# Last lower half of `w_down` in two parts of 256 columns, each combined and finished by itself; the second half of the second gate spread ahead of the last up product; two changes at the second normalisation

**Trace summary.** How to read it: one execution, slowest core, us unless ns; L and a number is a source line. 1 busy time by engine, 2 the same in 40 slices (tenths; PEclk the granted TensorE clock), 3 DMA queues, 4 the chain that set the end, 5 groups by cost and what they waited for, 6 DMA issues and landing times.

```text
span 647.7 us, 11025 instructions
## 1 busy us (share of the span) xinstructions
PE 581.7 (90%) x4524; PEld 406.3 (63%) x4524; DVE 212.6 (33%) x473; ACT 167.6 (26%) x302; POOL 30.7 (5%) x76
## 2 busy tenths in 40 slices
PE   0789999999899999989999999687999999998584
PEld 0478777788767676656575766355566667674252
DVE  0286777788832212011222221020121212121104
ACT  3164626672622121112121212000112121211101
POOL 1250220010100000000000000000000000000001
PEclk9969999999999999999999999788999999998888
DMA  8999599989999999999999999999999999999992
GB/s 325 385 333 385 178 378 392 409 306 395 422 386 369 364 422 407 421 421 420 420 421 420 421 422 419 421 421 420 421 422 419 420 421 421 421 421 419 421 379 106
DMA packets 49287, 252.56 MB, mean 390 GB/s; under 512 B 5816, under 2 KB 9024, under 8 KB 24912
## 3 DMA queue, kind: packets, MB, share of 16 engines
q1 hardware_dynamic: 47008, 246.50, 93.9%
q0 software_dynamic: 1840, 4.21, 2.1%
q10 hardware_dynamic: 384, 1.08, 0.4%
HBM read 250.06 MB, written 1.72 MB: 389 GB/s over the span
## 4 chain that ended last, share of the span: by engine, by line
PE 65%; DMA 25%; ACT 3%; SPq 3%; DVE 3%; issue 1%; ACTq 0%; DVEq 0%
PE bank L1209 22%; PE bank L1251 11%; DMA spare<-in_w_up 6%; PE bank L1180 6%; PE bank L1225 6%; DMA xn<-in_w_up 4%; DMA gb<-in_w_down 4%; DMA ring<-in_w_up 4%; PE bank L809 3%; DMA ring<-in_w_mod 2%; PE bank L855 2%; PE bank L859 2%; PE bank L851 2%; SPq L597 2%; DMA ring<-in_w_down 2%; DMA xt<-in_x_sample 1%
## 5 line engine op out<-in xcount | busy, mean ns | idle before, releaser
L1209 PE MATMUL bank<-ring,xe 128*64 128x256 f32 (+1 forms) x1680 | 179.8, 399 | 24.3 <-DMA ring<-in_w_up 10.1
L1209 PEld LDWEIGHTS bank<-ring,xe 128*64 128x64 f32 (+1 forms) x1680 | 118.3, 131 | 80.9 <-issue 46.4
L1251 PE MATMUL bank<-ring,actT 128*64 128x512 f32 (+1 forms) x400 | 87.5, 616 | 4.5 <-DVE actT L2189 2.1
L2187 DVE TENSOR_TENSOR act_e<-bank,sil 128x256 f32<-128x256 f32 x26 | 11.0, 425 | 188.2 <-ACT sil L1624 188.2
L2198 DVE SCALAR_TENSOR_TENSOR ylo<-bank,gslot,yhi 128x512 fp32r<-128x512 f32 x52 | 39.0, 751 | 86.9 <-ACT yhi L1632 86.9
L1632 ACT ACTIVATE yhi<-bank,gslot 128x512 fp32r<-128x512 f32 x52 | 35.8, 688 | 122.5 <-PE bank L1251 122.5
L1624 ACT ACTIVATE sil<-bank 128x256 f32<-128x256 f32 x26 | 10.0, 385 | 193.7 <-PE bank L1209 193.7
L1251 PEld LDWEIGHTS bank<-ring,actT 128*64 128x64 f32 (+1 forms) x400 | 25.4, 130 | 41.3 <-issue 40.7
L1180 PE MATMUL bank<-pone,hhi 128*128 128x256 f32 x200 | 50.0, 288 | 0.0
L1180 PE MATMUL bank<-pone,hlo 128*128 128x256 f32 x200 | 48.9, 282 | 0.0
L1225 PE MATMUL bank<-yhi,ptone 128*128 128x512 f32 x104 | 44.0, 423 | 1.7 <-DVE ylo L2198 1.7
(11 more groups left out here) (348 smaller groups left out, 767.5 us busy)
## 6 DMA issues: line engine op xcount, KB each, us to landing
ring<-in_w_gate SPq DMA_DIRECT2D x55, 1024.0 KB, 24.1
ring<-in_w_up SPq DMA_DIRECT2D x50, 1024.0 KB, 25.9
ring<-in_w_down SPq DMA_DIRECT2D x46, 1024.0 KB, 25.9
ring<-in_w_mod SPq DMA_DIRECT2D x12, 2048.0 KB, 13.2
ring<-in_w_in SPq DMA_DIRECT2D x5, 2048.0 KB, 16.3
gb<-in_w_down SPq DMA_DIRECT2D x7, 1024.0 KB, 26.0
gb<-in_w_up SPq DMA_DIRECT2D x5, 1024.0 KB, 21.3
xn<-in_w_gate SPq DMA_DIRECT2D x5, 1024.0 KB, 17.3
```

The costliest lines, as they stand in the source:

```text
L1209: ins = mm(bank[6][j * w:(j + 1) * w, part * FE:(part + 1) * FE], xe[:, k, slots], weights[:, k, :], start=(k == 0), stop=(k == KD - 1))
L1251: ins = mm(bank[4 + h][j * w:(j + 1) * w, :], actT[:, f, j * w:(j + 1) * w], weights[:, f, 512 * h:512 * h + 512], start=(f == 0), stop=(f ...
```

**Timings so far.**

| | before |
|---|---|
| time, median of 3 runs | 651.4 us (650.36 to 651.47) |
| profiled execution | 649.47 us, its span 647.7 us |
| TensorE matmul busy | 581.7 us (90% of the span) |
| VectorE, ScalarE, GpSimd busy | 212.6, 167.6, 30.7 us |
| DMA moved | 252.56 MB, mean 390 GB/s |
| chain that ended last | PE 65%, DMA 25%, ACT 3%, DVE 3% |
| `ylo` on VectorE (L2198), 128x512 | 52 times, mean 751 ns |
| last scaling on VectorE (L2251 x2), both blocks, 128x512 | 1.29 us, from 640.50 us |
| last store issued (L643) | 643.11 us |

**Task.**

```python
def moe_ffn(h, router_w, router_bias, w_gate, w_up, w_down, ws_gate, ws_up, ws_down):
    ...
    # scores, groups, top 8 of 64 experts per token -> gate [tokens, experts]
    def expert_block(args):
        tb, gb = args
        a = jax.nn.silu(jnp.einsum('td,edf->tef', tb, w_gate)) * jnp.einsum('td,edf->tef', tb, w_up)
        return jnp.einsum('tef,efd->td', a * gb[..., None], w_down)
    ...
    shared = (jax.nn.silu(t @ ws_gate) * (t @ ws_up)) @ ws_down
    return (routed.reshape(n_tok, d) + shared).reshape(b, L, d)

def trunk_layer(x, mod, rope, ctx, params):
    ...
    sh1, sc1, g1, sh2, sc2, g2 = jnp.split(mod, 6, axis=-1)
    hn = rms_norm(x, norm1_w) * (1 + sc1) + sh1
    y, ctx_out = token_mixers(hn, rope, ctx, w_in, q_norm_w, k_norm_w, b_gates, m_norm_w, w_out)
    x = x + g1 * y
    hn = rms_norm(x, norm2_w) * (1 + sc2) + sh2
    x = x + g2 * moe_ffn(hn, router_w, router_bias, w_gate, w_up, w_down, ws_gate, ws_up, ws_down)
    return x, ctx_out
```

**Modification.**

`FINAL` splits the last step's columns into three parts, 512 to 1023, 256 to 511 and 0 to 255, where there were two halves. The loads of the last four `w_down` matrices become twelve (four of 512 columns, eight of 256). The last down product, `yhi`, `ylo`, the combine, the scaling, the residual and the store follow the three parts; the combine of parts 0 and 1 is issued behind the down product of part 1; part 2 has a PSUM bank of its own. In a combine of the last step both blocks take `yhi` first and `ylo` after. The lower half of the second gate is spread behind the upper one, between the last gate and up products. The last store of the sample block is issued by ScalarE. In the front part the last output half of the sample block is computed in two quarters of 256 columns, the residual of the half ahead of it is added by GpSimd, and one load of the mLSTM's maximum rows on GpSimd's queue is issued later.

```diff
-                    "y0_0:7 y0_1:3 y1_0:0 hm0:1 y1_1:4 hm1:2 nT:6 x2T0:5 x2T2:6 rt0:1")
+                    "y0_0:7 y0_1:3 y1_0:0 hm0:1 y1_1:4 y1b:1 hm1:2 nT:6 x2T0:5 x2T2:6 rt0:4")
...
-        G2_BANKS = ((7, 6), (4, 5))
+        G2_BANKS = ((7, 4), (4, 5))
+        FINAL = (slice(512, 1024), slice(256, 512), slice(0, 256))
+        FINAL_BANK = (5, 4, 7)
+        N_FINAL = len(FINAL)
+
+        def final_out(i):
+
+            return bank[FINAL_BANK[i]][:, FINAL[i].start % 512:FINAL[i].start % 512 + FINAL[i].stop - FINAL[i].start]
+
+        def final_y(y, i):
+
+            return y[:, :, :].rearrange("p n c -> p (n c)")[:, FINAL[i]]
+
+        def final_acc(s, i):
+
+            n = FINAL[i].start // 512
+            return bank[2 * s + n][:, FINAL[i].start - 512 * n:FINAL[i].stop - 512 * n]
 
         def weights_of(kind, par, part, j, unit, again):
...
             load_first(2)
-            product(sp, "y1_1")
+            product(sp, "y1b")
...
+            sp.wait_ge(x1_ready, 3)
+            sp.wait_ge(x1_pool, 1)
             load_first(NTILE + 2)
             product(sp, "x2T3")
...
 
-            def load_columns(g, e, h):
-
-                w = slice(512 * h, 512 * h + 512)
+            def load_columns(g, e, i):
+
+                w = FINAL[i]
                 ins = sp.dma_start(tile(PLACE[g]).rearrange("p (j n) -> p j n", j=JF)[:, :, w],
                                    down_dram[e].rearrange("p (j n) -> p j n", j=JF)[:, :, w])
-                ins.then_inc(last_columns if h == 1 else tile_loaded[PLACE[g]], 16)
+                ins.then_inc(last_columns[i] if i < 2 else tile_loaded[PLACE[g]], 16)
 
             def refill(unit, experts, first=0, end=NTILE):
...
             experts = experts_of(UNITS - 1)
             refill(UNITS - 1, experts, end=8)
             released(REPLACES[UNITS * NTILE - 1])
-            for h in (1, 0):
+            for i in range(N_FINAL):
                 for j in range(NSLOT):
-                    load_columns(UNITS * NTILE - NSLOT + j, experts[j], h)
+                    load_columns(UNITS * NTILE - NSLOT + j, experts[j], i)
 
             def refill_again(experts, n):
 
...
+                    sp.wait_ge(final_ready[s], N_FINAL * turn + i + 1)
+                    sp.dma_start(o["y_sample" if s else "y_prompt"][0][:, FINAL[i]], outb[:, s, FINAL[i]]).then_inc(out_done, 16)
 
             sp.wait_ge(cnt_ready, 1)
             cnt = sp.value_load(cint[0:1, 0:1], min_val=0, max_val=NST * P + CAP)
...
             pool.wait_ge(bm_stored, 32)
             load_max_rows(0)
-            load_max_rows(1)
             evacuated(pool, "rg1")
             for c in range(CT):
                 pool.dma_start(g1_dram[:, MW * c:MW * c + MW],
                                rsb[P // CT * c:P // CT * c + NST, MODS.index("g1"), :]).then_inc(g1_stored, 16)
             product(pool, "s1_3")
+            load_max_rows(1)
             pool.dma_start(mw[:, :], t["m_norm_w"][0].partition_broadcast(P)).then_inc(mw_loaded, 16)
...
             evacuated(pool, "nT")
             pool.dma_start(o["new_mlstm_n"][0, 0].rearrange("a h d -> (a h) d"), nst[:, :]).then_inc(state_out, 16)
 
-            pool.wait_ge(x1_ready, 4)
+            evacuated(pool, "y1_0")
+            pool.tensor_tensor(xt[:, 1, 0:512], xt[:, 1, 0:512], gb[:, 1, 0:512], ALU.add).then_inc(x1_pool, 1)
+            pool.wait_ge(x1_ready, 3)
...
-                for i, w in enumerate((slice(512, 1024), slice(0, 512))):
-                    pool.wait_ge(scaled, 4 * turn + 2 * i + 1)
-                    pool.tensor_tensor(outb[:, 1, w], outb[:, 1, w], xt[:, 1, w], ALU.add).then_inc(final_ready[i][1], 1)
+                for i, w in enumerate(FINAL):
+                    pool.wait_ge(scaled, 2 * N_FINAL * turn + 2 * i + 1)
+                    pool.tensor_tensor(outb[:, 1, w], outb[:, 1, w], xt[:, 1, w], ALU.add).then_inc(final_ready[1], 1)
...
             output_half(1, 0, 0, lambda: m_out_transposes(0))
-            output_half(1, 1, 0).then_inc(wout_half_used, 1)
+
+            def output_quarter(name, lo, half):
+
+                out = (bank[where[name]] if half else claim(name))[:, 0:256]
+                tok, w = slice(P, 2 * P), slice(lo, lo + 256)
+                for k in range(4 * half, 4 * half + 4):
+                    mm(out, mixed_hi[:, k, tok], wout_hi[:, k, w], start=(k == 0), stop=False)
+                    mm(out, mixed_hi[:, k, tok], wout_lo[:, k, w], start=False, stop=False)
+                    ins = mm(out, xlo[:, k, tok], wout_hi[:, k, w], start=False, stop=(k == KD - 1))
+                return ins
+
+            output_quarter("y1_1", 512, 0)
+            output_quarter("y1b", 768, 0).then_inc(wout_half_used, 1)
             pe.wait_ge(wout_upper, 3)
             pe.wait_ge(wout_rest, 3)
             evacuated(pe, "hm0")
...
-            complete("y1_1", output_half(1, 1, 1, lambda: turn_tokens(0)))
+            complete("y1_1", output_quarter("y1_1", 512, 1))
+            turn_tokens(0)
+            complete("y1b", output_quarter("y1b", 768, 1))
             pe.wait_ge(rt_loaded, 32)
...
                 row = MODS.index("g2")
                 for s in range(NST):
                     ps = bank[G2_BANKS[n][s]]
+                    if (n, s) == (0, 1):
+                        pe.wait_ge(g2_kept, 1)
...
                         spread_g2(1)
-
-            def combine(par, n_pair, first=False, final=False, halves=(0, 1)):
+                        spread_g2(0)
...
-            def down(kind, par, n, unit, group, last, again, ends=False):
+            def combine_final(i):
+
+                if i == 2:
+                    pe.wait_ge(scaled, 2 * i)
+                for y, ready in ((yhi, y_hi), (ylo, y_lo)):
+                    pe.wait_ge(ready, (STEPS - 1) * 2 + (i + 1))
+                    for s in range(NST):
+                        ins = mm(final_acc(s, i), ptone[:, 1, s * P:s * P + P], final_y(y, i),
+                                 start=False, stop=False, skip_group_check=True)
+                ins.then_inc(all_done, 1)
+
+            def down_final(unit):
+
+                w = P // QUAD
+                pe.wait_ge(a_copied, STEPS)
+                pe.wait_ge(g2_kept, 2 * NST)
+                for i, cols_ in enumerate(FINAL):
+                    if i < 2:
+                        pe.wait_ge(last_columns[i], 16 * NSLOT)
+                    else:
+                        for j in range(QUAD):
+                            weights_ready(pe, QUAD, 1, 2, j, unit, False)
+                    for f in range(JF):
+                        for j in range(QUAD):
+                            weights = weights_of(QUAD, 1, 2, j, unit, False).rearrange("p (j n) -> p j n", j=JF)
+                            ins = mm(final_out(i)[j * w:(j + 1) * w, :], actT[:, f, j * w:(j + 1) * w],
+                                     weights[:, f, cols_], start=(f == 0), stop=(f == JF - 1))
+                    ins.then_inc(y_filled, 1)
+                    if i == 1:
+                        combine_final(0)
+                        combine_final(1)
+                combine_final(2)
...
-                    if ends and i == 0:
-                        spread_g2(0)
-                        combine(1, n, final=True, halves=(0,))
...
+                if ends:
+                    down_final(unit)
+                else:
+                    down(kind, 1, n + 1, unit, group, last, again)
 
             def first_round():
...
-                for n in range(2):
-                    act.wait_ge(x1_ready, 2 * s + n + 1)
-                    w = slice(512 * n, 512 * n + 512)
-                    A(xn[:, s * D + 512 * n:s * D + 512 * n + 512], xt[:, s, w], ACT.Square,
+                for n in range(2 + s):
+                    if s == 1:
+                        act.wait_ge((x1_pool, x1_quarter, x1_ready)[n], (1, 1, 3)[n])
+                    else:
+                        act.wait_ge(x1_ready, n + 1)
+                    w = ((slice(0, 512), slice(512, 1024)), (slice(0, 512), slice(512, 768), slice(768, 1024)))[s][n]
+                    A(xnv[:, s, :, :].rearrange("p k q -> p (k q)")[:, w], xt[:, s, w], ACT.Square,
                       accum_out=half_ss[:, s, n:n + 1]).then_inc(x2_squared, 1)
                 act.wait_ge(x2_first, s + 1)
-                act.wait_ge(x2_squared, 2 * s + 2)
-                A(rstd[:, 1, s:s + 1], half_ss[:, s, 1:2], ACT.Sqrt, bias=first_ms[:, s:s + 1],
+                act.wait_ge(x2_squared, (2, 5)[s])
+                A(rstd[:, 1, s:s + 1], half_ss[:, s, 1 + s:2 + s], ACT.Sqrt, bias=first_ms[:, s:s + 1],
                   scale=1.0 / D).then_inc(x2_root, 1)
...
+                if ends:
+                    for i in range(N_FINAL):
+                        act.wait_ge(y_filled, n_pair * 2 + (i + 1))
+                        A(final_y(yhi, i), final_out(i), ACT.Copy, scale=gslot[:, par:par + 1]).then_inc(y_hi, 1)
+                    return
                 for i, n in enumerate((1, 0)):
```

(104 more changed lines are left out.)

53 lines of the change are left out of this document (18 added, 35 removed).

**After the run.** Run time stayed within half a per cent, down by 0.49%.

The changed kernel takes 647.62 us (median of 5 runs, 647.08 to 648.03); the kernel before, 650.66 us in the same comparison (5 runs, 650.26 to 651.47). The ratio is 0.9951, 95% interval 0.9936 to 0.9967. The prediction was 648.4 us.

The account below looks back on a forecast made before the run. From the second third on, the weight stream was taken to set the pace, and the last `w_down` landing plus a serial tail the end. 651.4 - 2.1 (end) - 0.9 (front) gave about 648.4 us, range 646.7 to 650.6.

Parts of the forecast that it names:

- 2.1 us from the end: Kernel's end: 3.2 us saved behind the last landing, less 0.4 us for combines and 0.7 us for smaller packets.
- Halving the columns behind the last landing saves 3.2 us: Serial tail: down product 1.0 us less, `yhi` 0.3, `ylo` 0.3, combine 0.6, scaling and residual 0.8, store 0.2.
- Packets of 1 KB land the last columns 0.7 us later: Last 2 MB of weights: 1 KB packets, at the same cost per packet as 2 KB ones, land some 0.7 us later.
- strongest rival: Last transfer: 1 KB packets cost far more, landing 4 us or more later, about 652.8 us; slower was given 0.07.
- The combines of parts 0 and 1 delay the last down product by 0.4 us: On TensorE, these combines stand ahead of the last down product and make it an estimated 0.4 us late.
- Spreading the gate earlier is worth nothing: Second gate's spread fills a wait for up weights; the 2 us of TensorE removed were waiting time anyway: no gain.
- The last quarter gives 0.9 us in front: Before the router: halving scaling and residual add of 0.70 us each, and the square behind, saves about 0.9 us.
- What the front gains carries to the end: Expert stage: TensorE is saturated and its pace releases the tiles, so the front's 0.9 us should reach the end.

**Why the prediction was right in its sum and wrong in several of its steps.**

The kernel took 647.62 us, 3.0 us less than 650.66; 648.4 was forecast, 2.1 us from the end and 0.9 from the front. **The main cause of the gain is the end of the kernel:** the last columns in smaller parts, and the gate's lower half spread earlier. With the changes of the end alone the kernel took 1.8 us less (ratio 0.9972, interval 0.9957 to 0.9987), clear of noise; with those of the front alone it took 1.1 us less (0.9986, 0.9969 to 1.0002), which is not. In the profiles, the time from the last gate product to the end is 33.4 us in the kernel before, and 33.8 and 33.9 in two other kernels with the old end; it is 29.8, 30.0 and 30.5 us in the three kernels with the new end. The means, 33.7 and 30.1, differ by 3.6 us. Two more profiles divide them:

| last gate product to the end, us | gate's lower half spread behind the first down part | spread ahead of the last up product |
|---|---|---|
| two column parts | 33.4 to 33.9 | 32.2 |
| three column parts | 31.4 | 29.8 to 30.5 |

The third column part is worth 32.2 - 30.1 = 2.1 us with the early spread, and the early spread 31.4 - 30.1 = 1.3 us with three parts. All kernels of this table but those of its first cell also have two small edits (both `yhi` products first in the combine, the last store of the sample block from ScalarE); with them, the step down in the left column is 33.7 - 31.4 = 2.3 us and the step across the upper row 33.7 - 32.2 = 1.5. The times on one chip, 647.01 us with three parts and the early spread, 648.96 with two parts and 648.47 with the late spread, agree with that: 1.95 and 1.46 us, with intervals of about 1 us to either side on every one of the times.

Step by step:

- *Halving the columns behind the last landing saves 3.2 us: nearly right.* From the start of the last down product to the end of the last residual it took 643.08 - 635.62 = 7.46 us and takes 640.80 - 636.09 = 4.71, so 2.75 of the 3.0 us that I had summed for these steps. The down product went from 1.92 to 1.07 us (0.85 and not 1.0), `yhi` from 0.69 to 0.48, `ylo` from 0.75 to 0.48, so that ScalarE's and VectorE's steps lost 0.2 to 0.3 us and not half. In the two other kernels with the old end, and the three others with three parts, the same stretch took 7.5 us and 4.6 to 4.8. The 0.2 us counted for a smaller store did not show: from the last residual to the end of the span it was 4.62, 4.0 and 4.0 us with the old end and is 4.4 to 4.7 with three parts.
- *Packets of 1 KB land the last columns 0.7 us later: did not show.* Counted from the last gate product, the last landing came after 21.2, 20.7, 20.7 and 20.9 us with halves, and after 20.5, 20.9, 20.5 and 21.4 us with parts of 256 columns: 20.9 and 20.8 in the mean. The rate from 624 to 630 us did fall, from 379 to 353 GB/s, but the last landing did not move with it; why not stays open. The Trainium skill, in "DMA: Bandwidth & Descriptors", section "Specifications", puts the smallest transfer for line rate at 512 B. Packets of 1 KB are above that, and the unmoved landing agrees with it, but the rate does not: the DMA engines were busy all of the time from 624 to 630 us in both kernels (their busy share was 1.03 in the kernel before and 1.01 in the changed one), and with the smaller packets they moved 353 GB/s and not 379. On the rate the measurement decides. The forecast also took the last 4 MB for the only packets of 2 KB. They are that among the experts' weights, whose other loads come in packets of 8 KB; the front part has packets of 2 KB too. And its price for the strongest rival, a landing 4 us later, was set too high: 648.4 - 0.7 + 4 is 651.7 us and not 652.8.
- *The combines of parts 0 and 1 delay the last down product by 0.4 us: did not show.* It started at 636.09 us, 0.1 us behind the landing of the last columns at 636.0, as in the kernel before (635.62 and 635.49).
- *Spreading the gate earlier is worth nothing: this step failed.* I had read TensorE as waiting for the last columns anyway. That held for the profile of the kernel before, with 0.33 us of waiting. In the two other profiles with the old end it did not: the last columns had landed 1.8 and 1.5 us before the down product started, as the up product had run slower there (last section). With the column split the work ahead of the last down product fills the time up to the landing, 5.50 us busy of 5.50, and with the spread put back there the last columns lay 1.4 us in SBUF before TensorE came to them. The early place was free because TensorE waited there for the up weights: 2.26 us before, 0.95 us with the spread in it.
- *The last quarter gives 0.9 us in front: this step failed.* I had halved VectorE's multiply, its add and ScalarE's square behind the last output product. Measured from an operation of VectorE that the change does not touch (at 153.06 us) to the second block's router matmuls (at 168.37 us), the output quarters gained 0.00 us in the changed kernel; in four others with them they gained 0.01 us at best and lost 0.03 at worst. VectorE was full there from 162.20 us on. Four operations of 0.42 us replace two of 0.69 on its queue, which is 1.68 us for 1.38, the last product itself came 0.06 us later relative to the work ahead of it and that work 0.17 us later than before, and each of the three squares is followed by its own read of the sum, 0.19 us. Doing the first quarter ahead of VectorE's copies changed nothing. The other front change, a 512 KB load issued 13 us later, took away a wait of 0.37 us for the modulation weights in the profile; alone it gave a ratio of 0.9998, interval 0.9985 to 1.0012.
- *What the front gains carries to the end: only in part.* From the second block's router matmuls to the last gate product it took 445.9 us in the kernel before and 447.1 in the changed one. With the front changes alone, a lead of 0.95 us at the router was 0.55 us at the last gate product. The cause was not looked for.

By the profiles, then, the sum came out near by luck: the end gave more than the 2.1 us forecast, and the output quarters, from which the 0.9 us of the front were to come, gave nothing.

What stays open is how the time divides. By the times the end alone is worth 0.9 to 2.8 us, which holds the 2.1 us forecast, and the front alone anything from a loss of 0.1 to a gain of 2.0 us; by the profiles the end is worth about 3.6 us, counted from the last gate product. That product itself stood later in the three kernels with the new end (614.7 to 615.9 us) than in the three with the old one (613.7 to 614.3), but not in the two that have only a part of the new end (613.8 and 614.1). Counted from the router matmuls, the means of the same six profiles differ by 3.15 us, and their whole spans by 2.3. In the profile of the end alone a load of `w_in` landed late, and the last gate product stood 1.65 us later. Whether the early load of maximum rows makes such landings late more often was not settled: with the early load ScalarE waited 2.6 and 4.1 us for those weights in the two profiles there are, and with the later one 1.8 to 2.7 us in six. In five of those six the untouched operation of 153.06 us stood 0.6 to 1.0 us earlier than in the kernel before, and in the changed kernel at the same place. So the later load may give part of what the front was to give. With it alone the kernel took 0.4 us less, and the interval runs from 1.0 us less to 0.8 more, so this stays open.

**What to carry to other kernels.**

When the last weights arrive at a fixed time, split the last piece finely enough that little work stands behind the last landing, and then look again at everything that engine does in the stretch before the landing: work that was free in a wait there may set the end once the wait is filled, and belongs in an earlier wait. Halving the size of a step on a full engine is no gain if the other half and its fixed cost stand on the same queue. Measure a small change in a stretch from an untouched operation ahead of it, as that operation stood anywhere from 1.0 us earlier to 1.6 us later than before in the profiles here.

**What the runs showed of the hardware that I had not expected.**

The last up product, 64 matmuls, took 3.66 us in the changed kernel and 5.35 us in two kernels with the late spread. These are its rows in the timelines of the kernel before, the one with the front changes alone, the one with the later load of maximum rows alone, and the changed kernel:

```profile
624.52 3.66 PE L1209 MATMUL bank<-ring,xe 128*32 128x256 f32 x64 [2.26 <-DMA ring<-in_w_up]
```

```profile
623.79 5.35 PE L1228 MATMUL bank<-ring,xe 128*32 128x256 f32 x64 [2.77 <-DMA ring<-in_w_up]
```

```profile
624.20 5.35 PE L1209 MATMUL bank<-ring,xe 128*32 128x256 f32 x64 [2.69 <-DMA ring<-in_w_up]
```

```profile
625.41 3.66 PE L1245 MATMUL bank<-ring,xe 128*32 128x256 f32 x64 [0.95 <-DMA ring<-in_w_up]
```

In the two of 5.35 us the granted clock was 0.50 of full speed from 626 to 628 us, which is 1.2 GHz, the lower of its two levels, against 1.00, 2.4 GHz, in the other two. They are those in which TensorE had been idle for 2.69 and 2.77 us ahead; with 2.26 and 2.15 us it stayed at full clock, and with the spread in the gap, which leaves at most 0.95 us, all four profiles had 3.66 us. That the early spread spares the kernel the slow up product is what these eight profiles suggest; it was not tested by itself. The last gate product, behind a wait of 4.5 us or more, took 5.35 us in the two with the slow up product and 6.04 and 5.90 us in the two others with the late spread, so the two pairs differ in more than the wait. The rows of two such windows, front changes alone and changed kernel:

```profile
626.00:628.00 2.00, 2.00 (x24) 1.27 (x20) 0.00 (x0) 0.00 (x0) 0.00 (x0) 0.50 1.08 393
```

```profile
626.00:628.00 2.00, 2.00 (x44) 1.42 (x37) 0.00 (x0) 0.00 (x0) 0.00 (x0) 1.00 1.02 355
```

24 matmuls against 44 fall into the same 2 us. The slow product did not begin at the lower clock: it started at 623.79 us, and the clock fell about 1 us later, as rows of the front changes alone show:

```profile
624.00:624.50 0.50, 0.50 (x16) 0.37 (x12) 0.00 (x0) 0.00 (x0) 0.00 (x0) 1.00 1.02 377
...
625.00:625.50 0.50, 0.50 (x12) 0.34 (x8) 0.00 (x0) 0.00 (x0) 0.00 (x0) 0.50 1.05 389
```

The Trainium skill, in "TensorE: Matmul & The Clock Gate", section "HAM oscillation — how this bites in real kernels", describes how a wait for DMA between groups of matmuls makes the next group start at the lower clock. These profiles agree that the clock falls behind such a wait, but here the group had started at the higher one. The 1.7 us that this product cost did not reach the end in full: with it, the last gate product to the end was 33.8 and 33.9 us, without it 33.4.
